# Sample state updates contracted over the 32 token rows of four sequences, and a fourth buffer for the sample state-space states

### Which function is being tuned?

```python
# per layer (DEPTH = 1), on a prompt batch (zero state) and on a sample batch of 128 sequences of 8 tokens
def hybrid_layer(x, gdn_conv, gdn_S, ssm_conv, ssm_h, p):
    proj = rmsnorm(x, p['attn_norm_w']) @ p['w_in']
    qkv_raw, z_g, b_raw, a_raw, z_s, xbc_raw, dt_raw = jnp.split(proj, offs, axis=-1)
    q, k, v = conv+silu+l2norm of qkv_raw;  beta = sigmoid(b_raw);  g = -exp(A_log) * softplus(a_raw + dt_bias)
    o, gdn_S_new = gated_delta_chunked(q, k, v, g, beta, gdn_S)      # state (seq, 8 heads, 128, 128)
    xs, Bm, Cm = conv+silu of xbc_raw;  dt = softplus(dt_raw + ssm_dt_bias);  A = -exp(ssm_A_log)
    y, ssm_h_new = ssd_chunked(xs, dt, A, Bh, Ch, ssm_h)             # state (seq, 16 heads, 64, 128)
    ...
    x = x + concat(o, y) @ p['w_out']
    h2 = rmsnorm(x, p['ffn_norm_w'])
    return x + (silu(h2 @ p['w_gate']) * (h2 @ p['w_up'])) @ p['w_down'], new states

# the state updates, for a sequence of 8 tokens (one chunk):
#   gated delta:  S = S * g_last + k_dec^T @ v_new        k_dec, v_new: 8 x 128
#   state space:  h = h * exp(a_last) + (B * decay)^T @ (x * dt)     8 x 64 and 8 x 128
```

### Which lines change?

The moving operands `SXZ` and `BZ` no longer hold 16 masked copies of 128 columns, but 4. Copy j is masked by `RM4`, which is 1 in the rows of sequences j, j+4, j+8 and j+12, so that each group of 32 rows holds four sequences in four column blocks. The matmul number s4 contracts only the 32 rows of its own four sequences, with 32 rows of the stationary operand; its result is the same 128 x 512 tile. The two operands shrink from 8 KB to 2 KB per partition, and in the memory this frees `HN` gets a fourth buffer; the second and third no longer lie over `SX` and `SAE`, and the fourth does. The estimates and dependences of the scheduler are changed to match, and the first output tile that is written over the buffers is now number 4 instead of 5.

```diff
--- before.py
+++ after.py
@@ -748,7 +748,7 @@
         elif h == 4:
             w += [(V, ('sf5', 0))]
         p.add(P, ('so', h), 0.5, r, w)
-        p.add(L, ('sxz', h), 3.6, r, [(A, ('sxk', h))] + ([(P, ('su', h - 1, 3))] if h else [(P, ('y', 12, 15))]))
+        p.add(L, ('sxz', h), 1.27, r, [(A, ('sxk', h))] + ([(P, ('su', h - 1, 3))] if h else [(P, ('y', 12, 15))]))
         for s4 in range(4):
             w = [(L, ('sxz', h)), (A, ('skt', 1)), (P, ('sks', h, 3))]
             if h == 0 and s4 < 2:
@@ -788,10 +788,10 @@
         w = [(S, ('hnl', b - 1))] if b else DEND
         if b == 1:
             w.append((S, ('ssl',)))
-        elif b == 2:
+        elif b == 3:
             w += [(P, ('sxt', 1)), (P, ('alp',))]
-        elif b >= 3:
-            w.append(('dma', ('hns', b - 3), 1.0))
+        elif b > 3:
+            w.append(('dma', ('hns', b - 4), 1.0))
         p.add(S, ('hnl', b), 0.7, r, w)
         p.add('dma', ('hnl', b), 5.0, r, [(S, ('hnl', b), 1.0)])
     p.add(P, ('sbt',), 0.25, r, [(S, ('sbcl',), 3.5)], 'R', (A, ('sbt',)))
@@ -810,7 +810,7 @@
         p.add(A, ('smx', q), 0.62, r + 2, [(V, ('sme', q))], table='exp')
     for g in (0, 1):
         p.add(V, ('smd', g), 1.3, r + 2, [(A, ('smx', 2 * g + 1)), (A, ('smx', 2 * g)), (V, ('scb',))])
-        p.add(L, ('bz', g), 3.6, r, [(A, ('sbt',)), (S, ('ssl',), 4.5)] + ([(P, ('shu', 3, 3))] if g else []))
+        p.add(L, ('bz', g), 1.27, r, [(A, ('sbt',)), (S, ('ssl',), 4.5)] + ([(P, ('shu', 3, 3))] if g else []))
     for b in range(8):
         g = b // 4
         for s4 in range(4):
@@ -1134,6 +1134,7 @@
     UI['p'] = M.take("ui_p", 128)
     UI['s'] = Region(cstb_at + 512, 512).take("ui_s", 128)
     MS['s'] = S_.take("ms_s", 128)
+    RM4 = S_.take("rm4", 4)
 
     TMPA = Region(rbm_at, 21504).take("cw_rows", 2 * 2048 + 512 + 256)
     BDM = Region(MX_AT, 512).take("bdm", 128)
@@ -1170,7 +1171,7 @@
     M = Region(WB_AT, 2048)
     KQT = [M.take("kqt%d" % i, 256) for i in range(2)]
     M = Region(CV_AT, 8 * NOUT * 2)
-    SXZ = M.take("sxz", 2048)
+    SXZ = M.take("sxz", 512)
     SRH, SXB, SXK = ([M.take("%s%d" % (n, i), 128) for i in (0, 1)] for n in ("srh", "sxb", "sxk"))
     SMG = M.take("smg", 512)
     SMS = M.take("sms", 512, BF16)
@@ -1197,12 +1198,13 @@
     SYU = M.take("syu", 512)
     SMX = M.take("smx", 512)
     SMT = M.take("smt", 512, BF16)
-    BZ = M.take("bz", 2048)
+    BZ = M.take("bz", 512)
     X1_EARLY = (M.at - MX_AT) // 8192
-    hn2_at = M.at
+    HN += [M.take("hn1", 2048), M.take("hn2", 2048)]
+    hn3_at = M.at
     SX = M.take("sx", 1024)
     SAE = M.take("sae", 1024)
-    HN += [M.take("hn1", 2048), Region(hn2_at, 8192).take("hn2", 2048)]
+    HN += [Region(hn3_at, 8192).take("hn3", 2048)]
     HTS += [M.take("hts1", 512)]
 
 
@@ -1652,7 +1654,7 @@
             b = bank(PSU, 'su', h, s4)
             pe.wait_ge(*C.at('sxz', h))
             pe.wait_ge(*C.at('skt', h // 4))
-            put(pe.matmul(b, tl(SKT, h), tl(SXZ, s4, 512), start=True, stop=True), 'su', h, s4)
+            put(pe.matmul(b, tl(SKT, h)[32 * s4:32 * s4 + 32, :], SXZ[32 * s4:32 * s4 + 32, :], start=True, stop=True), 'su', h, s4)
 
         def str_(g):
             pe.wait_ge(*C.at('sfin', g))
@@ -1684,7 +1686,7 @@
             put(ins, 'alp')
 
         def sht(b_, s4):
-            hn = v3(HN[b_ % 3], 16)
+            hn = v3(HN[b_ % 4], 16)
             pe.wait_ge(*C.at('hn_in', b_))
             tr4(('sht', b_, s4), [hn[:, 4 * s4 + i, :] for i in range(4)])
 
@@ -1706,7 +1708,7 @@
             b = bank(PSU, 'shu', b_, s4)
             pe.wait_ge(*C.at('sxw', g))
             pe.wait_ge(*C.at('bz', g))
-            put(pe.matmul(b, tl(SXW, b_), tl(BZ, s4, 512), start=True, stop=True), 'shu', b_, s4)
+            put(pe.matmul(b, tl(SXW, b_)[32 * s4:32 * s4 + 32, :], BZ[32 * s4:32 * s4 + 32, :], start=True, stop=True), 'shu', b_, s4)
 
         def syt(g):
             b = bank(PSR, 'syt', g)
@@ -2878,7 +2880,7 @@
             tt(m, m, tl(SCB, g).unsqueeze(1).to_broadcast([128, 8, 128]), ALU.mult, 'smd', g)
 
         def shu(b, s4):
-            hn = v3(HN[b % 3], 16)
+            hn = v3(HN[b % 4], 16)
             dve.wait_ge(*C.at('alp'))
             dve.wait_ge(*C.at('ps', 'shu', b, s4))
             for i in range(4):
@@ -2940,7 +2942,7 @@
 
         for i, (ot, dq) in enumerate(OUTS):
             if dq == 0 and ot == X1_EARLY:
-                for b in (5, 6, 7):
+                for b in (4, 5, 6, 7):
                     dve.wait_ge(*C.at('sst_s', b))
             dve.wait_ge(*C.at('xin2', i))
             dve.wait_ge(*C.at('ps', 'out', ot, dq))
@@ -3026,6 +3028,11 @@
         done(pool.memset(RM, 1.0), 'rm0')
         done(select(RM, ('rm0',), [[-8, 16]], ALU.is_ge, 0.0, 0, 1), 'rm1')
         done(select(RM, ('rm1',), [[8, 16]], ALU.is_ge, 0.0, 7, -1), 'rm')
+        pool.wait_ge(*C.at('rm'))
+        for i in range(3):
+            rm_ = RM[:, 4 * i:4 * i + 4] if i == 0 else RM4
+            done(pool.tensor_tensor(RM4, rm_, RM[:, 4 * i + 4:4 * i + 8], ALU.add), 'rm4', i)
+            pool.wait_ge(*C.at('rm4', i))
         for ty in ('p', 's'):
             done(pool.memset(MS[ty], 1.0), 'ms0', ty)
             done(pool.memset(UI[ty], 1.0), 'ui0', ty)
@@ -3051,7 +3058,7 @@
         weights(2)
 
 
-        rm = RM.unsqueeze(2).to_broadcast([128, 16, 128])
+        rm = RM4.unsqueeze(2).to_broadcast([128, 4, 128])
 
         def w(k):
             if k >= 3:
@@ -3068,7 +3075,7 @@
                 pool.wait_ge(*C.at('ps', 'su', h - 1, 3))
             else:
                 pool.wait_ge(*C.at('ps', 'y', 12, 15))
-            done(pool.tensor_tensor(v3(SXZ, 16), SXK[h % 2].unsqueeze(1).to_broadcast([128, 16, 128]), rm, ALU.mult), 'sxz', h)
+            done(pool.tensor_tensor(v3(SXZ, 4), SXK[h % 2].unsqueeze(1).to_broadcast([128, 4, 128]), rm, ALU.mult), 'sxz', h)
 
         mask4 = MASKT['p'].unsqueeze(1).to_broadcast([128, 4, 128])
 
@@ -3098,7 +3105,7 @@
             pool.wait_ge(*C.at('sbt'))
             if g == 1:
                 pool.wait_ge(*C.at('ps', 'shu', 3, 3))
-            done(pool.tensor_tensor(v3(BZ, 16), tl(SBT, g).unsqueeze(1).to_broadcast([128, 16, 128]), rm, ALU.mult), 'bz', g)
+            done(pool.tensor_tensor(v3(BZ, 4), tl(SBT, g).unsqueeze(1).to_broadcast([128, 4, 128]), rm, ALU.mult), 'bz', g)
 
         def wo(q4):
             if q4 == 0:
@@ -3378,17 +3385,17 @@
                 sp.wait_ge(*C.at('mix_outs', 13, 14))
                 sp.wait_ge(*C.at('mix_outs', 13, 15))
                 sp.wait_ge(*C.at('sst_p', 13))
-            elif b == 2:
+            elif b == 3:
                 sp.wait_ge(*C.at('ps', 'sxt', 1))
                 sp.wait_ge(*C.at('ps', 'alp'))
-            else:
-                sp.wait_ge(*C.at('sst_s', b - 3))
-            dma(v3(HN[b % 3], 16), st_s[:, 2 * b:2 * b + 2].rearrange("s h p n -> (h p) s n"), 'hn%d' % (b % 3), 'hn_in', b)
+            elif b > 3:
+                sp.wait_ge(*C.at('sst_s', b - 4))
+            dma(v3(HN[b % 4], 16), st_s[:, 2 * b:2 * b + 2].rearrange("s h p n -> (h p) s n"), 'hn%d' % (b % 4), 'hn_in', b)
 
         def hns(b):
             for s4 in range(4):
                 sp.wait_ge(*C.at('shu', b, s4))
-            dma(sst_s[:, 2 * b:2 * b + 2].rearrange("s h p n -> (h p) s n"), v3(HN[b % 3], 16), 'sst_s%d' % (b % 3), 'sst_s', b)
+            dma(sst_s[:, 2 * b:2 * b + 2].rearrange("s h p n -> (h p) s n"), v3(HN[b % 4], 16), 'sst_s%d' % (b % 4), 'sst_s', b)
 
         def symo(g):
             sp.wait_ge(*C.at('sym', g))
```

### Where does the old version spend its time?

One profiled execution on the slowest core, in us unless ns is written; L12 is line 12 of the kernel. 1 busy time (PEld: TensorE's weight loads), 2 busy tenths in 40 slices (PEclk: granted clock), 3 DMA queues, 4 the chain that ended last, 5 costly groups with the idle time before them and its releaser, 6 DMA issues.

```text
span 2857.9 us, 57832 instructions; the slowest of 8 cores (2831.1 to 2857.9 us)
## 1 busy us (share of the span) xinstructions
PE 2609.4 (91%) x18963; PEld 1739.1 (61%) x18963; DVE 1485.4 (52%) x3262; ACT 917.9 (32%) x2487; POOL 331.1 (12%) x278
## 2 busy tenths in 40 slices
PE   5788989999989999989679799999999999999997
PEld 4577767778767777767567544544544454445543
DVE  5666776776766667668455323344234422443245
ACT  5735454565545464455321101200000000000004
POOL 3100000001100001111122100101110111101102
PEclk9999989999989999999868789999999999999999
DMA  9544243244342435554547884656744675467643
GB/s 226 130 77 73 51 74 65 61 68 77 68 67 58 66 56 62 57 68 58 132 136 206 208 153 96 94 64 76 89 52 52 74 89 65 40 74 89 74 43 135
DMA packets 517420, 250.47 MB, mean 88 GB/s; under 512 B 364649, under 2 KB 488453, under 8 KB 513418
## 3 DMA queue, kind: packets, MB, share of 16 engines
q0 software_dynamic: 307152, 105.00, 33.8%
q1 hardware_dynamic: 209838, 140.73, 19.2%
q10 hardware_dynamic: 144, 1.05, 0.1%
HBM read 302.02 MB, written 49.71 MB: 123 GB/s over the span
## 4 chain that ended last, share of the span: by engine, by line
PE 81%; DVE 7%; issue 4%; DMA 4%; ACT 3%; SPq 1%; DVEq 0%; POOL 0%; ACTq 0%; POOLq 0%
PE pb L1351 12%; PE pb L1791 12%; PE pb L1787 12%; PE pb L1800 12%; PE pb L1766 4%; PE pb L1385 4%; PE pb L1303 4%; PE pb L1293 3%; PE pb L1287 2%; DVE tmb L2342 2%; PE pb L1623 1%; PE pb L1517 1%; PE pb L1510 1%; DMA xs<-xin 1%; PE pb L1655 1%
## 5 line engine op out<-in xcount | busy, mean ns | idle before, releaser
L1351 PE MATMUL pb<-hT,w 128*128 128x348 bf16 (+1 forms) x2976 | 521.5, 321 | 34.0 <-DVE K L2345 14.2
L1351 PEld LDWEIGHTS pb<-hT,w 128*128 128x128 bf16 x2976 | 292.0, 101 | 176.5 <-issue 41.2
L2342 DVE TENSOR_TENSOR fft<-sil,pb 128x512 bf16<-128x512 f32 x132 | 73.2, 555 | 605.5 <-PE pb L1791 605.5
L1787 PE MATMUL pb<-h2t,wg 128*128 128x512 bf16 (+1 forms) x2112 | 364.7, 326 | 0.0
L1791 PE MATMUL pb<-h2t,wu 128*128 128x512 bf16 (+1 forms) x2112 | 364.7, 326 | 0.0
L2316 ACT ACTIVATE sil<-pb 128x512 f32<-128x512 f32 x132 | 64.8, 491 | 928.9 <-PE pb L1787 928.9
L1800 PE MATMUL pb<-wd,fft 128*128 128x512 bf16 x1584 | 344.0, 379 | 0.7 <-DVE x L2342 0.7
L2342 DVE TENSOR_TENSOR x<-x,pb 128x512 f32<-128x512 f32 x396 | 269.8, 687 | 70.4 <-PE pb L1800 70.1
L1787 PEld LDWEIGHTS pb<-h2t,wg 128*128 128x128 bf16 x2112 | 179.4, 98 | 168.3
L1791 PEld LDWEIGHTS pb<-h2t,wu 128*128 128x128 bf16 x2112 | 178.9, 98 | 166.1
L1800 PEld LDWEIGHTS pb<-wd,fft 128*128 128x128 bf16 x1584 | 154.5, 98 | 185.3 <-issue 1.6
(11 more groups left out here) (391 smaller groups left out, 3852.5 us busy)
## 6 DMA issues: line engine op xcount, KB each, us to landing
w<-w_in POOLq DMA_DIRECT2D x52, 512.0 KB, 7.3
wg<-w_gate POOLq DMA_DIRECT2D x44, 512.0 KB, 7.3
wu<-w_up POOLq DMA_DIRECT2D x44, 512.0 KB, 9.6
wd<-w_down POOLq DMA_DIRECT2D x11, 2048.0 KB, 21.5
xs<-xin SPq DMA_DIRECT2D x17, 1024.0 KB, 7.9
xs<-xin SPq DMA_DIRECT2D x36, 256.0 KB, 2.9
y<-yb SPq DMA_DIRECT2D x9, 1024.0 KB, 3.9
gbc<-GRd SPq DMA_DIRECT2D x32, 256.0 KB, 4.0
```

The lines of the kernel that those rows point to most:

```text
L1351: ins = pe.matmul(b[:, 0:n + 4], W3[:, kc, :], hT3[:, kc, t0:t0 + n + 4], start=(kc == 0), stop=(kc == 15))
L1787: ins = pe.matmul(b[:, 0:n], wg[:, kc, :], H2T3[:, kc, t0:t0 + n], start=(kc == 0), stop=(kc == 15))
L2342: done(dve.tensor_tensor(out, a, b, op), *what)
```

### How long did it take before?

| what | value |
|---|---|
| time, median of 3 runs | 2863.46 us (2859.87 to 2864.76) |
| time of the profiled execution | 2859.67 us |
| its span on the slowest core (core 1) | 2857.9 us |
| spans of the 8 cores | 2831.1 to 2857.9 us |
| mean granted TensorE clock of core 1 | 0.944 |
| busy, share of the span: TensorE, VectorE, ScalarE, GpSimd | 91%, 52%, 32%, 12% |
| chain that ended last: TensorE, VectorE, DMA | 81%, 7%, 4% |

### What was predicted before the run?

The prediction took the sample-state stage, about 1457 to 1666 us, as mostly busy TensorE with one large hole from waiting on a state store and load. Terms: 14 + 4 + 3 - 1 = 20 us, giving 2843 us, range 2820 to 2862.

### Faster or slower?

Run time went up by 1.9%.

The changed kernel takes 2918.45 us (median) against 2864.11 us, a ratio of 1.019 with a 95% interval of 1.0162 to 1.0217: about 54 us slower. Both medians count four executions, of which one each was in a second, slower state of the chip (3046.26 us before, 3003.34 us after); the ratio leaves these two out, and without them the medians are 2863.46 and 2913.28 us. The span of the profiled execution is 2922.1 us, on core 0; the eight cores lie between 2888.3 and 2922.1 us.

What follows compares the result with a forecast made beforehand.

Steps and rivals of the forecast that it cites:

- the term for the height of the contraction: Update matmuls of the sample states: no gain for contracting 32 rows instead of 128, and 1 us of loss.
- The rival: Sample stage, 1500 to 1620 us: granted clock falls to half, update matmuls take 40 us more, about 2883 us; slower: 0.10.
- The idle stretch: TensorE waiting for the last state load: a fourth buffer removes most of 17.25 us idle, 14 us counted.
- the warmer clock behind it: TensorE work after the idle stretch: 19.16 busy us at clock 0.59 would be about 11.3; 4 us counted saved.
- The GpSimd term: Masked operands on GpSimd, ten times: from 3.61 to an estimated 1.0 us each, bringing 3 us.

### Why the prediction of a gain was wrong

**The main cause.** The update matmuls of the sample states contract 32 rows instead of 128, and with them the granted TensorE clock of the whole sample stage falls from 0.78 to 0.82 (means of 1460 to 1640 us on the eight cores) to 0.50 to 0.54, the lower level of 1.2 GHz almost throughout. With these two lines changed alone, in the old order with the old buffers, the kernel took 72 us more (ratio 1.0252, 1.0223 to 1.0281), with a clock of 0.51 to 0.55. The changed kernel with its matmuls put back on 128 rows took 17 us less than before (0.9942), with 0.78 to 0.86. Between 0.9942 and the changed kernel's 1.019 lie 2.5%, about 71 us: 17 us gained and 71 lost make the 54 us that were measured. It was not idle time that took the clock down: from 1380 us to the output projection, mean of eight cores of one execution each, TensorE was idle for 61.9 us before and 26.5 us after, and busy for 213.0 us before and 300.1 us after.

**The step that failed** was the term for the height of the contraction: the prediction counted no gain and 1 us of loss for 32 rows instead of 128, since the matmuls keep their 512 columns. It was 71 us. That the columns set a matmul's time at a given clock was nearly right: the shortest record of such a matmul of the gated-delta states took 592, 591, 591 and 587 ns with 128, 96, 72 and 32 rows. What the term lacked is that the height moved the clock.

**The rival was named and underpriced.** The prediction told of a falling clock as its strongest other side, gave it a place within the chance of 0.10 for "slower", and worked out 2883 us by charging only the 64 update matmuls, at 0.86 us each or 55 us, with 40 us more. On the slowest cores these matmuls kept TensorE busy for 81.6 us before and 104.4 us after, 23 us more: 0.86 us is their time at full clock, which they did not all have before. TensorE's whole busy time from 1380 us to the output projection rose by 89 us there, from 221.1 to 310.3 us, so most of it is in matmuls that the change never touched. Those of the transposed state-space states (`pb<-sbc,hts`, 8 columns) went from 34.8 to 57.6 us, those of 16 columns (`pb<-skq,st`) from 39.2 to 55.0 us, and the transposes of the state-space states from 23.7 to 34.1 us. The tile view of these transposes, before and after (duration ns min/median/max):

```profile
L1287 PE MATMUL pb<-id,hn x128: 272/273/446, 1453.3 to 1652.4; 128*128 128x128 f32 x128
L1289 PE MATMUL pb<-id,hn x128: 417/421/475, 1447.1 to 1709.9; 128*128 128x128 f32 x128
```

The clock belongs to the engine, so everything on TensorE in the stage had to be charged. The profile before hinted at it:

```profile
core 1: us, PE busy (x) PEld busy (x) DVE busy (x) ACT busy (x) POOL busy (x), PEclk, DMA share, GB/s
...
1520.00:1540.00 20.00, 20.00 (x108) 17.35 (x107) 5.95 (x22) 3.00 (x8) 3.61 (x1) 0.67 0.56 161
```

TensorE was counted busy for 20.00 of 20 us with a clock of 0.67; 9.9 of those 20 us of the chain were matmuls of 16 columns. Full busy time did not mean full clock even there.

The Trainium skill, "TensorE: Matmul & The Clock Gate", section "What's actually happening", says that a monitor sets the clock by how busy TensorE has lately been. The traces agree only if busy isn't read as the profile's busy time: at 20.00 of 20 us busy the clock was 0.50 with 32 rows.

**The idle stretch, 14 us, and the warmer clock behind it, 4 us.** The prediction took most of the 17 us of idle TensorE away, since the last state load would wait for an earlier store. In the changed kernel the stretch was gone, but because TensorE was late. With 128 rows and four buffers it was still there: from 1600 to 1640 us the slowest core was idle for 14.5 us, before for 17.25 us, and from 1580 us to the output projection the mean of eight cores was 19.7 us, before 23.6 us. The short operand with three buffers had 17.9 us. So these traces do not show that the fourth buffer closed any of it. The wait for the buffer was indeed lifted, and behind it stood two others: on the slowest core the load is issued in order behind a wait for another transfer on SyncE's queue (at 1604.75 instead of 1618.56 us), and it took 26.93 instead of 21.83 us on DMA engines that were full with the output weights (four loads of 2048 KB), state stores and the mixing tile. The prediction saw the full DMA engines (share 1.09) and took only 3 us off for them. With the stretch the warmer clock stayed away too: from 1580 us to the output projection the clock was 0.77 with 128 rows and four buffers, before 0.78, and 0.51 in the changed kernel.

**The GpSimd term, 3 us, and the sum.** The masked operands went from 3.61 to 1.04 us, as estimated. With three buffers, 128 rows and the short operand the kernel was 1 to 16 us faster than before (0.997, 0.9944 to 0.9995), in which a new order of steps is contained; TensorE's idle time in the stage fell there by 15 us, from 61.9 to 47.1 us, against 3 us in the sum. The sum of 20 us is near the 17 us (10 to 23) that the change gives on 128 rows, but by luck and not by its terms: the buffer, which was to bring most of it, makes a difference of 1.6 us in idle time in these traces (47.1 and 45.5 us). How the 17 us divide between the short operand, the new order and the buffer stays open.

### What carries over to other kernels?

Cutting the rows that a matmul contracts saved no time on one that stands alone (2.00 us with 32 rows, 1.88 us with 128, both at the lower clock), and it took the clock of every matmul around it. In a stage whose clock is already below full, test the shorter contraction alone before building on it. Zeros in a full-height operand were the cheaper way here; of the operand before, 15 of 16 elements were zeros, and the clock held at 0.78 to 0.82. Before adding a buffer, look for what stands behind the wait that it lifts: here it was the load's place in an in-order queue and the full DMA engines.

### What did the runs show of the hardware?

The loss grows steadily as the height falls. With the update matmuls on 128, 96, 72 and 32 rows, all else as in the changed kernel, the ratios to the kernel before are 0.9942, 0.9997, 1.0086 and 1.019, and the clock from 1460 to 1640 us is 0.78 to 0.86, 0.71 to 0.77, 0.57 to 0.63 and 0.50 to 0.54 on the eight cores. In the kernel before, a height of 64 is no better than 32 (1.0286 and 1.0252), and the clock is near its lower level with both. What it is in a lower matmul that the clock answers to, the rows themselves or something that goes with them, these runs don't tell. A cost of changing between the two shapes of matmul is not a large part of the 71 us: a matmul on 32 rows that stands alone takes 2.00 us of the chain, one on 128 rows at the same clock 1.88 us, and 64 times the difference gives, as an estimate, 8 us.

Matmuls on different groups of 32 rows do run at the same time when they follow each other directly. From the timeline of TensorE in the changed kernel (start us, us; x2 is one update matmul, x4 two):

```profile
1567.24 1.06 PE L1657 MATMUL pb<-sxz,skt 32*128 32x512 f32 x1
...
1570.12 2.08 PE L1657 MATMUL pb<-sxz,skt 32*128 32x512 f32 x4
...
1573.94 2.07 PE L1657 MATMUL pb<-sxz,skt 32*128 32x512 f32 x2
```

Two took 2.08 us and one 2.07 us. On 128 rows at the lower clock, before the change, two took 3.75 us. In the kernel before with 64 rows, where the first two matmuls of four share their rows and so do the last two, two neighbours took 3.78 us, as this line shows behind the one of the kernel before:

```profile
1585.57 3.75 PE L1655 MATMUL pb<-sxz,skt 128*128 128x512 f32 x4 [2.04 <-POOL sxz L3071]
```

```profile
1586.72 3.78 PE L1655 MATMUL pb<-sxz,skt 64*128 64x512 f32 x4
```

The Trainium skill, "TensorEngine Tiling (Array Packing)", section "Key Properties", says that different tiles of the array can load weights and multiply in parallel, and this trace agrees for the matmuls. It was far from enough: between 1600 and 1650 us the changed kernel has five such pairs, one of them of an update of each kind, and six update matmuls that stand alone, and from 1650 to 1712 us there are none but single ones, with other matmuls between them.
